# New durations in the model that orders a diffusion backbone's engines, and a second pair of banks for attention scores

### Which function is being tuned?

```python
for l in range(DEPTH):
    mod = silu_c @ w_mod[l] + b_mod[l]
    sh1, sc1, g1, sh2, sc2, g2 = ...
    hx = modulate(rms_norm(x, norm1_g[l]), sh1, sc1)
    if l % 2 == 0:
        # pooled bands of u; softmax over [sink, 256 context keys, keys within 128 positions];
        # concatenate, then one output projection
        out_x, out_c = even_mixer(hx, hc, ...)
    else:
        # pointwise + GLU -> depthwise conv of width 31 -> LayerNorm -> swish -> pointwise
        out_x = conformer_conv(hx, ...)
    x = x + g1 * out_x
    x = x + g2 * sq_relu_mlp(modulate(rms_norm(x, norm2_g[l]), sh2, sc2), mlp_w1[l], mlp_w2[l])
    # layers 0 and 1 update the context tokens in the same way
return rms_norm(x, final_g)
```

### What was edited?

The table of durations gets new numbers: for TensorE, among others, `bd` goes from 1.55 to 0.46 us, `sc` from 0.45 to 0.22, `pv` from 0.8 to 0.44, `B` from 2.1 to 1.75. The fixed 0.2 us from an end to its visibility becomes a number for each engine, VectorE and ScalarE may start their next unit a little before the end of the last one, and a change between kinds of TensorE products costs 0.1 us in the model. Two transfer queues that run together no longer share half and half in all cases. Scores may take banks 2 and 3 as well as 0 and 1; other units take banks 2 and 3 only when no other is free. The units and their instructions stay the same.

```diff
--- before.py
+++ after.py
@@ -597,20 +597,26 @@
     return ("A",) + u[1:] if u[0] == "Ag" else u
 
 
-US = {"PE": {"s1": 1.73, "s2": 0.87, "mod": 0.95, "st": 0.5, "K": 1.73, "Q": 1.73, "rp": 0.25, "V": 2.1, "U": 1.73, "bd": 1.55, "sc": 0.45,
-             "pv": 0.8, "fold": 0.25, "O": 1.73, "Ag": 1.73, "A": 1.73, "B": 2.1, "S": 0.5, "C": 1.73},
-      "ACT": {"head": 2.8, "s1": 0.6, "sq": 0.62, "st": 1.35, "nm": 0.75, "sc": 1.02, "rc": 1.3, "V": 0.6, "fold": 0.6, "Ag": 0.6, "Bi": 0.68,
-              "Bq": 0.63, "lnm": 0.6, "lnr": 1.3, "lnp": 0.82},
-      "DVE": {"s1": 0.7, "s2": 0.75, "mod": 0.17, "ab": 0.5, "nm": 0.85, "fo": 0.88, "K": 1.4, "Q": 1.4, "rp": 0.7, "U": 0.7, "bd": 0.7, "mk": 0.74,
-              "dn": 0.7, "fi": 0.7, "O": 0.75, "A": 0.7, "w4": 1.25, "By": 0.45, "lnv": 2.1, "lnp": 1.4, "C": 0.75},
-      "POOL": {"nm": 1.31, "ad": 1.4, "load": 0.85, "consts": 3.0, "taps": 1.7},
-      "SP": {"x": 0.4, "pwf": 0.4, "rope": 0.8, "zero": 9.0, "A": 0.4, "ld": 1.5, "fo": 0.4}}
-DMA = {"x": 8.4, "pwf": 1.1, "rope": 2.1, "zero": 1.0, "A": 0.6, "ld": 2.3, "fo": 2.1, "load": 7.0, "consts": 3.0, "taps": 0.9}
-LANDS = {"SP": 1.6, "POOL": 2.8}
+US = {"PE": {"s1": 1.73, "s2": 0.865, "mod": 0.81, "st": 0.43, "K": 1.73, "Q": 1.73, "rp": 0.22, "V": 1.8, "U": 1.73, "bd": 0.46, "sc": 0.22,
+             "pv": 0.44, "fold": 0.22, "O": 1.73, "Ag": 1.73, "A": 1.73, "B": 1.75, "S": 0.43, "C": 1.73},
+      "ACT": {"head": 1.37, "s1": 0.6, "sq": 0.62, "st": 1.41, "nm": 0.72, "sc": 1.02, "rc": 1.35, "V": 0.6, "fold": 0.6, "Ag": 0.6, "Bi": 0.69,
+              "Bq": 0.62, "lnm": 0.6, "lnr": 1.35, "lnp": 0.81},
+      "DVE": {"s1": 0.69, "s2": 0.75, "mod": 0.16, "ab": 0.4, "nm": 0.78, "fo": 0.75, "K": 1.29, "Q": 1.29, "rp": 0.68, "U": 0.69, "bd": 0.69, "mk": 0.69,
+              "dn": 0.69, "fi": 0.69, "O": 0.75, "A": 0.69, "w4": 1.22, "By": 0.42, "lnv": 2.09, "lnp": 1.48, "C": 0.75},
+      "POOL": {"nm": 1.31, "ad": 1.28, "load": 0.85, "consts": 3.0, "taps": 1.7},
+      "SP": {"x": 0.4, "pwf": 0.4, "rope": 0.8, "zero": 9.0, "A": 0.4, "ld": 1.85, "fo": 0.4}}
+MODE = {"sc": 1, "pv": 2, "B": 3}
+SWITCH = 0.1
+OVERLAP = {"DVE": 0.08, "ACT": 0.1}
+DMA = {"x": 8.4, "pwf": 1.1, "rope": 2.1, "zero": 1.0, "A": 0.4, "ld": 1.6, "fo": 2.1, "load": 7.0, "consts": 3.0, "taps": 0.9}
+LANDS = {"SP": 1.1, "POOL": 2.8}
 SMALL = {"s1", "s2", "K", "Q", "V", "O", "st", "nm", "sq", "ad", "Ag", "A", "B", "S", "C", "lnp"}
 TABLE_OF = {"st": 1, "sc": 1, "rc": 1, "lnr": 1, "Ag": 2, "lnp": 3}
-SIGNAL = 0.2
+SIGNAL = {"PE": 0.2, "ACT": 0.05, "DVE": 0.05, "POOL": 0.1, "SP": 0.05}
 SCARCE = 2
+SECOND_PAIR = [2, 3]
+SMALL_ROWS = {"POOL": 0.55, "SP": 0.25}
+LARGE_ROWS = {"POOL": 0.5, "SP": 0.5}
 SLACK = {"mod": 6.0, "B": 2.5, "st": 1.0, "proj": 0.5, "sc": 0.3, "pv": 0.4, "rp": 0.3}
 LATER = {("DVE", "w4"): 1.5, ("DVE", "lnp"): 1.0, ("DVE", "nm"): 0.5, ("ACT", "sq"): 0.5, ("ACT", "lnp"): 0.3}
 
@@ -628,7 +634,7 @@
 def duration(eng, u):
     us = US[eng][u[0]]
     if u[0] == "st" and eng == "PE" and by_ones(*u[1:]):
-        us = 1.8
+        us = 1.73
     if u[0] in SMALL and tile_of(u) == CTX:
         us = 0.55 * us + (0.05 if eng != "PE" else 0.0)
     return us
@@ -637,6 +643,16 @@
 def dma_work(u):
     half = (u[0] == "x" and u[1] == CTX) or (u[0] in ("A", "ld") and tile_of(u) == CTX) or (u[0] == "load" and slot_of(u[1])[1] == 1)
     return DMA[u[0]] * (0.5 if half else 1.0)
+
+
+def sharing(flying):
+    if not all(flying.values()):
+        return None
+    return SMALL_ROWS if flying["SP"][0][1][1][0] in ("A", "ld") else LARGE_ROWS
+
+
+def rate(queue, shares):
+    return shares[queue] if shares else 1.0
 
 
 class Plan:
@@ -659,7 +675,7 @@
         free_at = {e: 0.0 for e in QUEUES}
         flying = {"SP": deque(), "POOL": deque()}
         moved = 0.0
-        table = 0
+        table, mode = 0, 0
         left = sum(len(q) for x in heads.values() for q in x.values())
         scores = {l: sum(1 for x in STEPS if x[0] == l) for l in (0, 2)}
         wait_for = {}
@@ -680,26 +696,29 @@
             kept = {0, 1} if any(0 < scores[l] < total for l, total in SCORES.items()) else set()
             return [b for b in free_banks if b not in kept]
 
+        def free_pairs():
+            return [pair for pair in ([0, 1], SECOND_PAIR) if pair[0] in free_banks and pair[1] in free_banks]
+
         while events:
             first = min(events)
             events.remove(first)
             now, _, e, u = first
 
             while moved < now and any(flying.values()):
-                part = 1.0 / sum(1 for q in flying.values() if q)
-                step = min([now - moved] + [q[0][0] / part for q in flying.values() if q])
+                shares = sharing(flying)
+                step = min([now - moved] + [q[0][0] / rate(x, shares) for x, q in flying.items() if q])
                 moved += step
-                for q in flying.values():
+                for x, q in flying.items():
                     if q:
-                        q[0][0] -= step * part
+                        q[0][0] -= step * rate(x, shares)
                         if q[0][0] < 1e-6:
                             n_ev += 1
                             what = q.popleft()[1]
                             events.append((max(moved + LANDS[what[0]], now), n_ev) + what)
             moved = now
             if any(flying.values()):
-                part = 1.0 / sum(1 for q in flying.values() if q)
-                events.append((now + min(q[0][0] / part for q in flying.values() if q), -1, None, None))
+                shares = sharing(flying)
+                events.append((now + min(q[0][0] / rate(x, shares) for x, q in flying.items() if q), -1, None, None))
             if u is not None:
                 done[(e, u)] = now
                 for what, b, x in gives.get((e, u), ()):
@@ -728,7 +747,7 @@
                     if e == "PE":
                         n = banks_of(u)
                         if k == "sc":
-                            if not (0 in free_banks and 1 in free_banks):
+                            if not free_pairs():
                                 continue
                         elif n > len(usable()):
                             continue
@@ -753,16 +772,19 @@
                 self.order[e].append(u)
                 self.begin[(e, u)] = now
                 us = duration(e, u)
+                if e == "PE" and MODE.get(k, 0) != mode:
+                    mode = MODE.get(k, 0)
+                    us += SWITCH
                 if e == "ACT" and TABLE_OF.get(u[0], table) != table:
                     table = TABLE_OF[u[0]]
                     us += 1.3
                 if e == "PE" and banks_of(u):
                     n = banks_of(u)
                     if k == "sc":
-                        got = [0, 1]
+                        got = free_pairs()[0]
                         scores[u[1]] -= 1
                     else:
-                        got = sorted(usable(), key=lambda b: free_banks[b][1])[:n]
+                        got = sorted(usable(), key=lambda b: (b in SECOND_PAIR, free_banks[b][1]))[:n]
                     self.bank[u] = got
                     self.before[u] = [free_banks.pop(b)[0] for b in got]
                     for part, b in enumerate(got):
@@ -775,8 +797,9 @@
                     b = min(free_tmp)
                     self.tmp[u] = (b, free_tmp.pop(b))
                     gives.setdefault(("ACT", u), []).append(("tmp", b, u))
+                end = now + us + SIGNAL[e]
+                us -= OVERLAP.get(e, 0.0)
                 free_at[e] = now + us
-                end = now + us + SIGNAL
                 if u[0] in DMA and e in flying:
                     flying[e].append([dma_work(u), (e, u)])
                     events.append((now + us, -1, None, None))
@@ -1378,7 +1401,7 @@
                     else:
                         if ahead("PE", u):
                             e.wait_ge(pe[k], NTH[u])
-                    e.activation(PP[i % NPP][:, :, :], PSP[0][:, :, :], AF.Exp, scale=0.125).then_inc(act["sc"], 1)
+                    e.activation(PP[i % NPP][:, :, :], PSP[PLAN.bank[u][0] // 2][:, :, :], AF.Exp, scale=0.125).then_inc(act["sc"], 1)
                 elif k == "rc":
                     if ahead("DVE", ("dn",) + u[1:]):
                         e.wait_ge(dve["dn"], NTH[("dn",) + u[1:]])
```

### What did one profiled run look like?

The page is one execution under the profiler, slowest core; times in us unless marked ns, Lnnn a source line. Parts: engine busy times, 40 slices in busy tenths (PEclk is TensorE's granted clock), DMA queues, the critical chain, the costliest instruction groups (busy, mean ns, idle before and its releaser), DMA issues.

```text
span 3089.9 us, 43506 instructions; the slowest of 8 cores (3070.8 to 3089.9 us)
## 1 busy us (share of the span) xinstructions
PE 2941.8 (95%) x17932; PEld 1377.2 (45%) x17932; DVE 2018.5 (65%) x2992; ACT 1190.8 (39%) x1902; POOL 435.2 (14%) x394
## 2 busy tenths in 40 slices
PE   3899999999999989999999989999999999999997
PEld 2443555545544444555544433444444434444443
DVE  1755866666756768666669656656667557766568
ACT  3757511111554655111127566211126546411114
POOL 1312200000311303000014012100004011200003
PEclk9999999999999999999999999999999999999998
DMA  9590357311235754753312110576132485133112
GB/s 176 113 140 4 55 82 108 58 28 29 55 77 117 107 122 75 116 82 48 52 31 35 31 25 6 83 118 94 28 55 40 120 150 100 14 55 55 28 28 109
DMA packets 210918, 220.22 MB, mean 71 GB/s; under 512 B 13088, under 2 KB 183584, under 8 KB 210720
## 3 DMA queue, kind: packets, MB, share of 16 engines
q0 software_dynamic: 143136, 147.97, 32.3%
q1 hardware_dynamic: 67584, 69.47, 8.5%
HBM read 347.96 MB, written 17.40 MB: 118 GB/s over the span
## 4 chain that ended last, share of the span: by engine, by line
PE 83%; DVE 8%; DMA 5%; ACT 3%; SPq 1%; issue 1%; POOL 0%; DVEq 0%; POOLq 0%; ACTq 0%
PE ps L818 83%; DVE yb L824 2%; DVE TMP L827 2%; DVE X L827 2%; DMA g<-gscratch 1%; DMA wr<-w_mod 1%; DMA wr<-w_in 1%; ACT P L821 1%; DMA gscratch<-gst 1%; DVE outb L827 1%; DVE hid L824 1%; SPq L1784 1%; DMA ros<-ropes 1%; ACT H L821 1%; DMA X<-xT 0%
## 5 line engine op out<-in xcount | busy, mean ns | idle before, releaser
L818 PE MATMUL ps<-H,wr 128*128 128x512 bf16 (+1 forms) x6624 | 1406.0, 368 | 4.4 <-DVE H L824 2.5
L827 DVE SCALAR_TENSOR_TENSOR X<-ps,MODV,X 128x512 f32<-128x512 f32 (+1 forms) x1296 | 903.8, 718 | 165.2 <-PE ps L818 100.8
L818 PE MATMUL ps<-hid,wr 128*128 128x512 bf16 (+1 forms) x4608 | 977.7, 369 | 19.3 <-DVE hid L824 14.8
L818 PEld LDWEIGHTS ps<-H,wr 128*128 128x128 bf16 x6624 | 640.0, 98 | 719.5 <-issue 33.3
L821 ACT ACTIVATE RB<-ps 128x512 f32<-128x512 f32 (+1 forms) x648 | 370.1, 572 | 1364.0 <-PE ps L818 1323.1
L824 DVE TENSOR_TENSOR hid<-RB 128x512 bf16<-128x512 f32 (+1 forms) x576 | 402.4, 702 | 521.2 <-ACT RB L821 520.6
L818 PEld LDWEIGHTS ps<-hid,wr 128*128 128x128 bf16 x4608 | 447.3, 98 | 510.9 <-issue 15.2
L1725 POOL TENSOR_TENSOR HF<-HF 128x512 f32<-128x512 f32 (+1 forms) x152 | 196.8, 1295 | 482.7 <-ACT HF L821 469.0
L827 DVE SCALAR_TENSOR_TENSOR TMP<-X,AB,RST 128x512 f32<-128x512 f32 (+1 forms) x296 | 233.9, 821 | 33.5 <-ACT RST L821 17.1
L821 ACT ACTIVATE H<-TMP,AB 128x512 bf16<-128x512 f32 (+1 forms) x296 | 195.4, 687 | 68.6 <-DVE TMP L827 68.2
L821 ACT ACTIVATE HF<-X 128x512 f32<-128x512 f32 (+1 forms) x304 | 174.2, 601 | 102.2 <-DVE X L827 64.2
(11 more groups left out here) (81 smaller groups left out, 1400.6 us busy)
## 6 DMA issues: line engine op xcount, KB each, us to landing
wr<-w POOLq DMA_DIRECT2D x64, 1024.0 KB, 10.2
wr<-w_mod POOLq DMA_DIRECT2D x48, 1024.0 KB, 9.7
g<-gscratch SPq DMA_DIRECT2D x256, 135.0 KB, 3.1
wh<-pw POOLq DMA_DIRECT2D x22, 512.0 KB, 6.3
X<-xT SPq DMA_DIRECT2D x4, 2048.0 KB, 11.4
wr<-pw POOLq DMA_DIRECT2D x8, 1024.0 KB, 8.3
gscratch<-gst SPq DMA_DIRECT2D x64, 128.0 KB, 1.9
outT<-outb SPq DMA_DIRECT2D x16, 512.0 KB, 2.9
```

What stands on the lines that cost most here:

```text
L818: return self.carry(self.engine.matmul(*args, **kw))
L827: return self.carry(self.engine.scalar_tensor_tensor(*args, **kw))
```

### How fast was the old version?

| what | value |
|---|---|
| time before, median of 3 runs | 3090.45 us (3087.83 to 3092.25) |
| the profiled execution's own time | 3091.43 us |
| its span, slowest core | 3089.9 us (cores: 3070.8 to 3089.9) |
| TensorE busy | 2941.8 us (95%) |
| VectorE busy | 2018.5 us (65%) |
| ScalarE busy | 1190.8 us (39%) |
| GpSimd busy | 435.2 us (14%) |
| chain that ended last, TensorE's share | 83% |
| mean granted TensorE clock, slowest core | 0.986 |

### What did the forecast say?

TensorE was taken as the bound but not gapless, busy 2941.8 of 3089.9 us. Savings of 12 us of gaps and 7 us of clock made 19 us: 3090 - 19 = 3071 us, range 3042 to 3098.

### Did it help?

The edit cost 0.52% of the run time.

The changed kernel takes 3109.18 us against 3090.36 us for the kernel before; 10 runs each. The ratio is 1.0052, 95% interval [1.0037, 1.0067]: slower by half a per cent.

The account below looks back on a forecast made before the run.

Parts of the forecast that it names:

- Only order and banks change, so gains and losses lie in the gaps of the mixer layers: Mixer layers: gain only from gaps, 36.5 us in four stretches, and the low clock after them, about 20 us.
- The second pair lets a score run during an exponential; half of the 9.6 us goes: Attention: a second bank pair lets scores run during the 1023 ns exponential, removing about half of 9.6 us of waits.
- The new model places more work in front of a late input; a third of the gaps and of the slow clock goes, 19 us: Mixer layers: more work ahead of late inputs saves 12 us of gaps, exponential's part included, and 7 us of clock.
- The tail is set by transfers and the final norm: Kernel's end: left as it is, no gain or loss counted, since transfers and the final norm set it.
- The other side: ScalarE: earlier scores' exponentials delay normalized tiles, adding half again of 25.3 us, about 3103 us; slower given chance 0.21.

### Why was the prediction wrong?

It forecast 3071 us, in a range of 3042 to 3098; the measured time is 3109 us. **The main cause of the slowdown: the convolution's transfers, the reload above all, became too short in the model.** A reload alone, from first issue to last landing, went there from 2.3 + 1.6 = 3.9 us to 1.6 + 1.1 = 2.7 us, while the changed kernel's trace shows a median of 4.9 to 5.1 us. The planned order therefore puts the convolution's products ahead of their data, and TensorE, which runs in that order, stands and waits. With the old times of a lone transfer put back alone (work and landing of reload and store, issue of a reload), the kernel took 3070.71 us (ratio to before 0.9936, against 1.0052 with the whole change), and TensorE's waits for reloads went from 33.8 to 2.2 us. This one part of the change costs over one per cent; the rest of it together is a gain of 0.64%. That the kernel then meets the forecast of 3071 us is in part luck: by lost time (what a stage takes beyond its products' own time at full clock) the two attentions and layer 1's convolution gain 28 us against the kernel before, and layer 3's convolution and the tail, in which no loss was forecast, lose 12 us.

Point by point:

- *Only order and banks change, so gains and losses lie in the gaps of the mixer layers.* Right as far as it goes: the MLP stretches lose at most 1.4 us in any variant. The tail, which was left as it is, moved by 5.4 us.
- *The second pair lets a score run during an exponential; half of the 9.6 us goes.* The size was right (4.7 us are left), the cause was not: with the second pair alone these waits stayed at 10.7 us, and with the new durations alone, on one pair, they fell to 4.5 to 5.9 us. What the pair alone does is to take layer 2's attention from 47.3 to 34.2 us of lost time, while layer 0's rises from 35.6 to 43.2; the kernel's time did not change (ratio 0.9994 [0.9983, 1.0005]).
- *The new model places more work in front of a late input; a third of the gaps and of the slow clock goes, 19 us.* This is the step that failed. It looked only at TensorE's times, which the old model overstated, and took it that a table nearer to TensorE is nearer everywhere. The same change shortened the reload, which the old model had too short already, and took the store from above to below what the trace shows (2.2 to 1.5 us, against a median of 1.9): the waits for the convolution's reloads, 19.6 us, were in the list of what would shrink, and grew to 33.8. Two rows stood against it: the diff's 1.6 + 1.1 us, and the page of the kernel before, which has a median of 3.1 us from issue to landing for one of the four pieces that a reload issues one after the other:

```profile
g<-gscratch SPq DMA_DIRECT2D x256, 135.0 KB, 3.1
```

- *The tail is set by transfers and the final norm.* Also wrong: the new durations alone moved it from 25.4 to 30.9 us, because eight output pieces (7.17 us) came ahead of the last two `hid` pieces on VectorE and TensorE stood for 8.48 us. In layer 3's convolution (22.0 to 29.8 us) they brought one wait of 9.9 to 11.3 us for a reload, and the kernel was 0.49% slower with them alone.
- *The other side: exponentials crowd ScalarE ahead of the normalized tiles, about 3103 us.* The time was near, the mechanism wasn't: attention gained 19 us in all, and waits for normalized tiles grew by only 5 us, from 25.3 to 30.4.

The Trainium skill's page "DMA: Bandwidth & Descriptors", section "Anatomy of one DMA — SWDGE (gpsimd) path", gives a transfer a fixed cost of about 2.0 us, mostly the confirmed landing at the target, plus bytes over 436 GB/s. By it a piece of 135 KB would take about 2.3 us, an estimate of that page for transfers issued from GpSimd. The pieces here, issued from SyncE, take a median of 3.1 to 3.2 us, and the store of 128 KB 1.9 us; the measured numbers decide. The four pieces are issued one after the other, 0.47 us apart in the median, so either way the last one lands later than 2.7 us after the first issue.

What is open: how the cost of the shorter transfers divides among the four numbers that were put back together (reload, store, landing, issue). In layer 3's convolution the wait depends on the order: with the old lone times in the changed kernel its long wait for a reload is gone, 7.0 us for a normalized tile stand in its place on every core, and the stage still loses 29.3 us. The second pair alone raised layer 0's waits for exponentials from 3.1 to 6.5 us on core 7; why, no run shows. The new transfer model alone, on the old durations, cost 9.6 us in layer 1 with a total that isn't clear of the noise (1.0023 [0.9994, 1.0053]); so its full cost appears only with the new durations. That TensorE then comes to the products sooner would explain it, but no run shows this. And no run changed a number that should have no effect, so how far a mere reshuffling of the order moves the time is not measured; against it stands that the times of four kernels that differ only in the transfer part of the model follow how late their reloads come against the plan, from 1.3 us early in the mean (ratio 0.9936) to 3.0 us late (1.009).

### What carries over to other kernels?

An order fixed by a model was punished on one side here: inputs that came later than planned stopped the in-order engine, while planning them later than they came cost nothing that the times show. The fastest variant is not the one with the truest mean reload (the whole old transfer model, 0.1 to 0.3 us late) but the one whose reload is planned 1.0 to 1.3 us too long in the mean. When several numbers of such a model change, compare each with the trace, from the issue of the first piece to the landing of the last, above all those that get shorter; and compare the kernels at equal work, since the gain of one stage hides the loss of another.

### What did the runs show of the hardware?

A reload of four pieces (135 KB each in 64 of the 72) takes a median of 4.9 to 5.1 us from first issue to last landing in the changed kernel, though one piece lands a median of 3.1 to 3.2 us after its issue; beside a stream of weights, one took 10.7 us, and a store, at a median of 1.9 us, took 8.1 us.

The stretch of that reload, 1000 to 1100 us, ran at a granted clock of 0.93 (a mean of the two levels, 1.2 and 2.4 GHz) with TensorE busy 81.66 us, and at 1.00 with it busy 95.76 us in the kernel with the old lone times. In it TensorE stood 8.13 us, up to 1083.56 us, for that reload; from 1079 to 1088 us the granted clock was 0.50, the lower level. The convolution's products show it: 32 of them took 1.91 us ahead of the stall, and 24 took 2.75 us right behind it:

```profile
1066.75 1.91 PE L841 MATMUL ps<-g,w 128*32 128x512 bf16 x32
```

So the gaps cost their length and slower products as well. The Trainium skill's page "TensorE: Matmul & The Clock Gate", section "What's actually happening", has the throttled rate as the default, which activity releases; the lower clock of the stretch with the gaps, 0.93 against 1.00, agrees.
